# The sum of squares of the pre-norm taken over rows instead of columns, with the early loads and steps in another order

## What was changed

The squares of a row are summed by ScalarE (`accum_out`) from a second copy of x, one row of x on each partition (`x_rows`, 0.5 MB a tile); root and reciprocal are then taken on one column. A product of that column, repeated to 128 columns, with the identity spreads it over the partitions, and the normalisation reads it from PSUM. The first tile keeps squares in columns, in two halves. Five tiles of rows have places of their own, the others share one. The first eight weight panels have places of their own too. The first value job is done in two parts, the high-by-high products first; the early steps and loads are reordered. The diff, cut:

```diff
+EARLY_ROWS = [1, 3, 4, 5, 6]
+ROWS = [1] + list(range(3, NB + 1)) + [2]
...
-        def square(p):
-            for i in range(len(PIECES[p])):
-                add(("sq", p, i))
-
         def stages(p):
 
-            return [("sq", p), None, ("ss", p), ("norm", p), ("hilo", p)]
+            tiles = len(PIECES[p])
+            return [("sq", p, i) for i in range(tiles)] + [("root", p), ("norm", p), ("hilo", p)]
 
         def job_and_stage(j):
 
             stage = between.pop(0) if between else None
             self.jobs.append(j)
             add(("job", j))
-            if stage and stage[0] == "sq":
-                square(stage[1])
-            elif stage and stage[0] != "ss":
+            if stage:
                 add(stage)
+            if stage and stage[0] == "root":
+                add(("spread", stage[1]))
             add(("evac", j))
-            if stage and stage[0] == "ss":
-                job(stage)
-
-
-        square(0)
+
+
+        first = ("v", 0, 0)
+        add(("sq_columns", 0))
+        add(("root", 0))
+        add(("spread", 0))
         split(("v", 0))
-        job(("ss", 0))
         add(("norm", 0))
-        split(("v", 1))
-        square(1)
+        self.panels.append(("v", 1))
+        add(("w_hi", ("v", 1)))
         add(("hilo", 0))
-        job(("ss", 1))
+        add(("w_lo", ("v", 1)))
+        add(("sq", 1, 0))
+        add(("root", 1))
+        self.jobs.append(first)
+        add(("job_hi", first))
+        add(("spread", 1))
         add(("norm", 1))
+        add(("job", first))
+        add(("hilo", 1))
         split(("v", 2))
+        add(("evac", first))
         split(("v", 3))
-        self.jobs.append(("v", 0, 0))
-        add(("job", ("v", 0, 0)))
-        add(("hilo", 1))
-        add(("evac", ("v", 0, 0)))
         split(("k", 0))
 
-        between = [step for step in stages(2) if step] + stages(3)
-        for i, (slot, g) in enumerate([(0, 1), (1, 0), (1, 1)]):
+        between = [None] + stages(2) + stages(3)
+        for i, (slot, g) in enumerate([(1, 0), (0, 1), (1, 1)]):
             job_and_stage(("v", slot, g))
-            split(("k", i + 1))
-            if i == 0:
-                add(("rel",))
-        add(("prepare",))
+            if i < 2:
+                split(("k", i + 1))
         for j in range(PAIRS):
             job_and_stage(("k", 0, j))
-            if j == 2:
+            if j == 1:
+                split(("k", 3))
+            elif j == 2:
+                for n in range(OWN_PLACE, OWN_PLACE + WST):
+                    add(("load_w", n))
                 split_ahead()
+        add(("rel",))
...
+        def k_halves(p):
+
+            return [slice(0, KT // 2), slice(KT // 2, KT)] if p < 2 else [slice(0, KT)]
...
-        self.pool_panels = [q for q in self.panels if q[0] == "k" or q in (("v", 1), ("v", 2))]
+        self.pool_panels = [("v", 0)] + [("k", i) for i in range(PAIRS - 1)]
...
+            def load_row(t):
+                if t in EARLY_ROWS:
+                    sp.dma_start(row_tile(t), x_rows[t]).then_inc(early_row_loaded[EARLY_ROWS.index(t)], 16)
+                else:
+                    i = ROWS.index(t)
+                    if i > len(EARLY_ROWS):
+
+                        sp.wait_ge(row_squared, i)
+                    sp.dma_start(row_tile(t), x_rows[t]).then_inc(row_loaded, 16)
...
-            sp.dma_start(offs[:, :], offsets).then_inc(offsets_loaded, 16)
-            load_x(0)
+            for half, ks in enumerate(k_halves(0)):
+                sp.dma_start(xs[:, 0, ks, 0:P], x_tiles[0][:, ks, :]).then_inc(x0_loaded[half], 16)
+            sp.dma_start(ident[:, :], ident_c).then_inc(ident_loaded, 16)
             sp.dma_start(data[:, :], data_c).then_inc(consts_loaded, 16)
             load_w(0)
-            load_x(1)
             load_w(1)
-            load_w(2)
+            load_row(1)
+            sp.dma_start(xs[:, 0, :, P:2 * P], x_tiles[1]).then_inc(x1_loaded, 16)
+            for n in range(2, 7):
+                load_w(n)
+            load_row(3)
+            load_row(4)
+            load_x(2)
+            load_w(7)
+            sp.dma_start(offs[:, :], offsets).then_inc(offsets_loaded, 16)
             sp.dma_start(shp[:, :], shape_c).then_inc(shapes_loaded, 16)
             sp.dma_start(causal[:, :], causal_c).then_inc(shapes_loaded, 16)
             sp.dma_start(rel[:, :], rel_c).then_inc(shapes_loaded, 16)
+            load_row(5)
+            load_row(6)
+            load_row(7)
...
-                    elif st[0] == "hilo" and st[1] + 2 < len(PIECES):
+                    elif st[0] == "load_w":
+                        load_w(st[1])
+                    elif st[0] == "hilo" and 1 <= st[1] < len(PIECES) - 2:
                         load_x(st[1] + 2)
+                    elif st[0] == "sq" and plan.squares.index(st[1:]) >= len(EARLY_ROWS):
+
+                        at = plan.squares.index(st[1:]) + 1
+                        if at < len(ROWS):
+                            load_row(ROWS[at])
...
+                elif st[0] == "sq_columns":
+                    for half, ks in enumerate(k_halves(0)):
+                        act.wait_ge(x0_loaded[half], 16)
+                        act.activation(sq_cols[:, half, :, :].rearrange("p n k -> p k n"), xs[:, 0, ks, 0:P], ACT.Square
+                                       ).then_inc(columns_squared, 1)
                 elif st[0] == "sq":
...
-                    if i == 0:
-                        act.wait_ge(x_loaded[p % 2], 16 * sum(len(PIECES[x]) for x in range(p % 2, p + 1, 2)))
-                        if c >= 3:
-
-                            act.wait_ge(projected, plan.job_no["k", c - 2, PAIRS - 1] + 1)
-                        elif c == 2:
-
-                            act.wait_ge(eb_stored, 16)
-                            act.wait_ge(prepared, 6)
-                    act.activation(squares_of(p, i), xs[:, p % 2, :, i * P:(i + 1) * P].rearrange("p k (a n) -> p a k n", a=2),
-                                   ACT.Square).then_inc(squared, 1)
-                elif st[0] == "split" and st[1] in plan.act_hi:
...
+                    tiles = slice(PIECES[p][0], PIECES[p][-1] + 1)
+                    if p == 0:
+                        act.wait_ge(total_0, 1)
+                        src = bank[3][:, 0:1]
+                    else:
+                        act.wait_ge(row_squared, ROWS.index(PIECES[p][-1]) + 1)
+                        src = row_sums[:, tiles]
+                    act.activation(roots[:, tiles], src, ACT.Sqrt, bias=eps[:, :], scale=1.0 / D).then_inc(rooted, 1)
+                elif st[0] in ("split", "w_hi") and st[1] in plan.act_hi:
...
                     p = st[1]
                     c, cols = piece_columns(p)
-                    act.wait_ge(normed_h, KT * (p + 1))
-                    act.activation(h_of(c, 0)[:, :, cols], xs[:, p % 2, :, 0:piece_width(p)], ACT.Copy).then_inc(h_hi, 1)
+                    if c >= 3:
+
+                        act.wait_ge(projected, plan.job_no["k", c - 2, PAIRS - 1] + 1)
+                    elif c == 2:
+
+                        act.wait_ge(eb_stored, 16)
+                        act.wait_ge(prepared, 6)
+                    for ks in k_halves(p):
+                        act.wait_ge(normed_h, KT * p + ks.stop)
+                        act.activation(h_of(c, 0)[:, ks, cols], xs[:, x_buffer(p), ks, x_columns(p)], ACT.Copy).then_inc(h_hi, 1)
...
-                elif st[0] == "split" and st[1] in plan.dve_panels:
+                if st[0] == "sq_columns":
+                    for half in range(2):
+                        dve.wait_ge(columns_squared, half + 1)
+                        dve.tensor_reduce(ssq[:, half, :], sq_cols[:, half, :, :], AX.X, ALU.add).then_inc(columns_summed, 1)
+                elif st[0] == "root":
+                    p = st[1]
+                    tiles = slice(PIECES[p][0], PIECES[p][-1] + 1)
+                    dve.wait_ge(rooted, p + 1)
+                    dve.reciprocal(factors[:, tiles], roots[:, tiles]).then_inc(factored, 1)
+                elif st[0] in ("split", "w_lo") and st[1] in plan.dve_panels:
...
                     w = piece_width(p)
-                    dve.wait_ge(act_took, plan.jobs_by_act[plan.job_no["ss", p]])
-                    chain(dve.reciprocal(rms[:, 0:w], rms[:, 0:w]))
+                    if p == 0:
+                        dve.wait_ge(consts_loaded, 16)
+                        dve.wait_ge(prepared, 4)
+                    else:
+                        wait_x(dve, p)
+                    dve.wait_ge(spread, p + 1)
                     for k in range(KT):
-                        dve.scalar_tensor_tensor(out=xs[:, p % 2, k, 0:w], in0=xs[:, p % 2, k, 0:w],
-                                                 scalar=data[:, D_G + k:D_G + k + 1], in1=rms[:, 0:w],
+                        dve.scalar_tensor_tensor(out=xs[:, x_buffer(p), k, x_columns(p)], in0=xs[:, x_buffer(p), k, x_columns(p)],
```

(153 more changed lines are left out.)

67 lines of the change are left out of this document (31 added, 36 removed).

## What the kernel has to compute

```python
def rms_norm(x, g):
    return x * lax.rsqrt(jnp.mean(x * x, axis=-1, keepdims=True) + RMS_EPS) * g

# x: (1, 2048, 1024), w_in: (1024, PROJ_W)
h = rms_norm(x, g_pre)
z = jnp.einsum('bsd,dp->bsp', h, w_in) + b_in
qa, ka, va, ga, qf, kf, vf, gf, fz, ma, mb = split_columns(z)
ya = swa_sink_attention(qa, ka, va, sinks, rel_bias) * jax.nn.silu(ga)    # window of 128, 8 heads
log_f = jax.nn.log_sigmoid(fz)
yb = forgetting_attention(qf, kf, vf, log_f) * jax.nn.silu(gf)            # q.k/8 + c_t - c_s, causal, 8 heads
merged = jax.nn.sigmoid(ma) * (ya @ w_br_a) + jax.nn.sigmoid(mb) * (yb @ w_br_b)
out = x + rms_norm(merged @ w_out, g_post)
```

## The kernel as it stood

| | before |
|---|---|
| time, median of 3 runs | 421.36 us (421.32 to 430.63) |
| profiled execution, span of the slowest core | 418.9 us |
| spans of the 8 cores | 414.2 to 418.9 us |
| PE busy | 373.1 us (89%) |
| DVE busy | 310.5 us (74%) |
| ACT busy | 223.2 us (53%) |
| POOL busy | 91.9 us (22%) |
| DMA | 52.30 MB, mean 125 GB/s |

### One profiled run, no edit

The page is one execution under the profiler, slowest core; times in us unless marked ns, Lnnn a source line. Parts: engine busy times, 40 slices in busy tenths (PEclk is TensorE's granted clock), DMA queues, the critical chain, the costliest instruction groups (busy, mean ns, idle before and its releaser), DMA issues.

```text
span 418.9 us, 8562 instructions; the slowest of 8 cores (414.2 to 418.9 us)
## 1 busy us (share of the span) xinstructions
PE 373.1 (89%) x3201; PEld 289.2 (69%) x3201; DVE 310.5 (74%) x733; ACT 223.2 (53%) x497; POOL 91.9 (22%) x101
## 2 busy tenths in 40 slices
PE   0079859999999999999999998999998998899994
PEld 0057738855688557884488776989887887786661
DVE  1897898978667936675227467898899898787775
ACT  2455447273735435352226365778786797554633
POOL 0237904050403030042020003222121231100000
PEclk9998969999999999999999999999999999999998
DMA  6668341622131511101040445755445536848102
GB/s 158 203 178 252 116 139 63 203 77 75 54 99 50 152 50 52 30 24 50 0 77 8 140 144 186 237 176 173 158 152 175 166 116 209 295 120 280 55 0 101
DMA packets 31282, 52.30 MB, mean 125 GB/s; under 512 B 1770, under 2 KB 20874, under 8 KB 31242
## 3 DMA queue, kind: packets, MB, share of 16 engines
q1 hardware_dynamic: 31242, 51.76, 39.7%
HBM read 50.47 MB, written 1.28 MB: 124 GB/s over the span
## 4 chain that ended last, share of the span: by engine, by line
PE 79%; DVE 13%; ACT 3%; issue 2%; DMA 2%; SPq 0%; DVEq 0%; ACTq 0%
PE bank L1344 36%; PE bank L1337 21%; PE bank L1317 5%; PE bank L1427 4%; PE bank L1442 4%; PE bank L1380 3%; DVE x_stage L1128 3%; DMA w_stage<-w_v 2%; PE bank L1405 2%; DVE probs_t L1227 2%; DVE w_ring L1120 1%; DVE square_sums L1112 1%; PE bank L1303 1%; PE bank L1341 1%; PE bank L1407 1%
## 5 line engine op out<-in xcount | busy, mean ns | idle before, releaser
L1344 PE MATMUL bank<-h_own,w_ring 128*128 128x256 f16 (+1 forms) x792 | 93.0, 274 | 1.0 <-issue 1.0
L1344 PEld LDWEIGHTS bank<-h_own,w_ring 128*128 128x128 f16 x792 | 76.8, 98 | 12.5 <-issue 1.2
L1337 PE MATMUL bank<-wv,h_chunks 128*128 128x260 f16 x672 | 77.8, 277 | 0.0
L1344 PE MATMUL bank<-h_chunks,wk 128*128 128x512 f16 (+1 forms) x384 | 74.1, 352 | 0.0
L1337 PEld LDWEIGHTS bank<-wv,h_chunks 128*128 128x128 f16 x672 | 66.4, 99 | 10.7 <-issue 0.5
L1120 DVE SCALAR_TENSOR_TENSOR w_ring<-w_stage,w_ring 128x1024 f16<-128x1024 f32 x42 | 54.8, 1304 | 9.4 <-ACT w_ring L953 6.5
L1344 PEld LDWEIGHTS bank<-h_chunks,wk 128*128 128x128 f16 x384 | 37.5, 98 | 34.0
L1056 DVE SCALAR_TENSOR_TENSOR keys<-bank,bias,keys 64x512 f16<-64x512 f32 (+1 forms) x40 | 25.7, 643 | 30.8 <-ACT keys L892 30.1
L892 ACT ACTIVATE keys<-bank,bias 64x512 f16<-64x512 f32 (+1 forms) x40 | 23.9, 598 | 43.4 <-PE bank L1344 43.0
L819 POOL TENSOR_SCALAR w_ring<-w_stage 128x1024 f16<-128x1024 f32 x19 | 20.9, 1102 | 98.0 <-PE bank L1344 98.0
L1128 DVE SCALAR_TENSOR_TENSOR x_stage<-x_stage,data,rms 128x256 f32<-128x256 f32 (+1 forms) x80 | 39.5, 565 | 0.4
(11 more groups left out here) (152 smaller groups left out, 616.0 us busy)
## 6 DMA issues: line engine op xcount, KB each, us to landing
w_stage<-w_p SPq DMA_DIRECT2D x46, 512.0 KB, 3.6
x_stage<-x_tiles SPq DMA_DIRECT2D x17, 512.0 KB, 5.3
c_row<-forget_c SPq DMA_DIRECT2D x8, 576.0 KB, 4.9
w_out_stage<-w_p SPq DMA_DIRECT2D x8, 512.0 KB, 6.2
c_row<-forget_c SPq DMA_DIRECT2D x8, 448.0 KB, 4.8
w_stage<-w_v SPq DMA_DIRECT2D x4, 520.0 KB, 9.6
x_own<-x_own SPq DMA_DIRECT2D x1, 1024.0 KB, 11.9
out<-result_rows SPq DMA_DIRECT2D x4, 256.0 KB, 2.1
```

The lines of the kernel that those rows point to most:

```text
L1337: ins = pe.matmul(dst[:, 0:2 * VP], h_of(c, a)[:, k, t * P:(t + 1) * P], wv16[:, b, k, 2 * g * VP:2 * (g + 1) * VP], **flags)
L1344: ins = pe.matmul(dst[:, 0:n_cols], w[a][:, k, :], h_of(c, b)[:, k, 0:n_cols], **flags)
```

## On the chip

Change in run time: +6.5%.

| | before | changed |
|---|---|---|
| time, median | 421.36 us | 448.72 us (446.85 to 450.67) |
| ratio to before | 1 | 1.0649, 95% interval 1.0609 to 1.0688 |
| span of the slowest core, profiled | 418.9 us | 444.2 us |
| mean granted TensorE clock, dies | 0.987, 0.986 | 0.966, 0.968 |

The changed kernel is 6.5% slower, 27.3 us.

A forecast was written before the change was run, and what follows sets the result against it. The prediction took the first 58 us as bound by operand preparation on VectorE and the DMA, not by TensorE. Opening the wide stretch 12.5 us earlier, with nothing more gained, gave 421.4 - 12.5 = 408.9, so 409 us, range 403 to 416.

The forecast's parts named there:

- the start: Before the wide stretch of projections: it opens at about 46 us instead of 58.5, 12.5 us earlier.
- The first product: At the kernel's start: first product at about 15 us instead of 22.5, starting on high parts alone.
- the value jobs: In the start, after the first product: the value jobs end at about 33 us.
- the key jobs: In the start, after the value jobs: four key jobs, 10.8 us in all, end at about 44 us.
- its inputs, 46 us at 176 GB/s: Ahead of the wide stretch: about 8 MB of inputs take 46 us at the earlier mean rate, less if the queue runs fuller.
- Taking reductions and wide reciprocals off VectorE: In the first 58 us: row sums come with ScalarE's square; before, reductions for two tiles took 3.69 us.
- From there TensorE is full ... some tenths are lost to waits for rows: From the wide stretch on: spreading products cost what summing products cost, nothing more is gained, some tenths are lost.
- its strongest way to the other side: Later rows, single buffer: ScalarE stands up to 2.5 us at 12 rows, 30 us, about 439; slower by over 2%: 0.07.

## Afterwards

### Why the prediction was wrong

The prediction said 409 us, faster by 12.4 (a start 12.5 us shorter, and nothing behind it). The kernel took 448.7, slower by 27.3 (ratio 1.0649, interval 1.0609 to 1.0688).

**The main cause.** The rows of all tiles but the first few share one place in SBUF, so the load of a row can be issued only when ScalarE has squared the row before it, and it lands 5.7 us after its issue (median of 12). ScalarE waited 27.6 us for rows, in five waits; root, reciprocal and the product that spreads the factor hang on them; and that product stands in the program order of TensorE, which therefore stood up to 5.1 us at a time in the later chunks and then ran its next products at a lower clock. With a second place for these rows as the only edit, the changed kernel took 428.6 us, 20.1 less. The second cause is an order of loads. Weight panel 8, the ninth to be loaded, was issued at 44 us behind a load that waited for VectorE, and ScalarE stood 13.6 us for it. With the loads of panels 8 to 10 moved ahead of that one as the only edit, the kernel took 439.9 us, 8.8 less (3 to 15 by the interval), and with both edits 419.6, 9.0 less than with the second place alone. Together the two give 29.1 us, a little more than the loss.

**Right in sum, in part by luck: the start.** The forecast let the first wide stretch of projections open at about 46 us instead of 58.5, and it opened at 47.1. The first product began at 14.4, forecast about 15. Behind it two misses cancelled: the value jobs (the products for the values of the first two tiles) ended at 30.2, forecast 33, and the key jobs took 13.3 us, to 43.6, forecast 10.8, to 44, as TensorE stood 2.1 us for the last weight panel of the keys. The forecast then let the stretch wait for its inputs, 46 us at 176 GB/s; the transfers ran at 305 GB/s from 10 to 40 us, and what held it was 2.8 us of register reads. Taking reductions and wide reciprocals off VectorE did what was said: they fell from 47.0 to 3.0 us.

**Wrong: "From there TensorE is full ... some tenths are lost to waits for rows".** This is the step that failed. The stretch behind the opening took 37.4 us more than before, 26.4 of it in seven gaps and most of the rest in slower products behind them. The forecast had priced the very mechanism, as its strongest way to the other side: one buffer, a landing of 5.3 us against a job of 2.7, up to 2.5 us at each of 12 rows, 30 in all, about 439 us. That was right in kind, and its sum came near ScalarE's 27.6 us by luck: there were five waits, not 12, and they were up to 8.5 us long. Its chance of 0.07 was too low, and its term in the sum, some tenths, had no price behind it. It looked at the row alone. A row's load also stands behind other loads in SyncE's program, two of x (1 MB) among them: in four of the five cases it was issued 0.9 to 4.2 us after its place had come free. And nothing stood in the forecast for the clock, which was at half speed for a time behind the gaps of 7.9, 5.6, 5.1 and 3.2 us.

**Not seen: what else the start moved.** The forecast named only the transfers for the first jobs of the second chunk, not the one panel behind them that ScalarE needs in order. Nor did it see two small moves of the diff that cost nothing at the old place: the reads of seven offset registers, from the idle start to behind the key jobs (2.7 to 3.7 us of idle TensorE), and the preparation of tiles 5 and 6 (piece 3), two jobs later (a gap of 5.6 us). With both causes of the loss taken away the kernel was still only 0.4% faster than before. With the two squares of pieces 2 and 3 merged into one step each it stayed at 420.2 us, since the gap only moved; with panel 8 split behind the root of piece 3 as well it took 414.6 (one execution); and with the registers read at the start too the slowest core at the full clock ended 2.6 us earlier still, which makes about 412 by estimate. So some 9 of the 12.5 us forecast from the start could be had once the waits behind the start were gone.

**What is not the cause.** The traffic of the later rows: without 11 of their 12 loads, and else the same as the kernel of 419.6 us, it took 419.4 and 420.2. What the five early rows (2.6 MB) cost is not shown. The new products: those that spread the factors take 7.9 us of TensorE against 6.8 for the summing products before, and they stand in the kernel of 419.6 us too.

### What to carry to other kernels

A gain at the start is worth only what no later wait takes back: follow each operand that the engines' programs ask for next, in order, until the saving has passed the last of them. A buffer with one place puts the whole landing of its load, with the queue in front of it, between two uses, so compare that with the distance between the uses, and in a program order shared by several producers count every engine that stands behind the wait. A load goes into the issuing engine's program ahead of any load that waits for an engine, if its own place is free.

### What the runs showed that was not expected

- The normalisation, with its factor in PSUM instead of SBUF, got faster: 476 ns instead of 561 for the 128x256 pieces, 344 instead of 575 for the 128x128 ones (means over all pieces of both kernels). The groups by form, of before (0 to 240 us), then of the changed kernel (0 to 262 us):

```profile
L1128 DVE SCALAR_TENSOR_TENSOR x_stage<-x_stage,data,rms 128x256 f32<-128x256 f32 x56 | 27.4, 561 | 0.2
...
L1128 DVE SCALAR_TENSOR_TENSOR x_stage<-x_stage,data,rms 128x128 f32<-128x128 f32 x24 | 12.1, 575 | 0.1
```

```profile
L1248 DVE SCALAR_TENSOR_TENSOR x_stage<-x_stage,data,bank 128x256 f32<-128x256 f32 x56 | 22.6, 476 | 2.2 <-PE bank L1438 2.0
...
L1248 DVE SCALAR_TENSOR_TENSOR x_stage<-x_stage,data,bank 128x128 f32<-128x128 f32 x24 | 6.5, 344 | 2.1 <-PE bank L1438 2.0
```

No run here isolates the reason.

- With no early load held back the transfers were full from 10 to 40 us: 305 GB/s at a share of 1.01, against 209 GB/s at 0.71 before. The forecast had put its inputs at 176 GB/s. The rows of windows (busy by engine, PEclk, DMA share, GB/s), before and changed:

```profile
10.00:40.00 30.00, 16.62 (x100) 11.74 (x100) 24.76 (x32) 14.31 (x19) 13.07 (x9) 0.94 0.71 209
...
10.00:40.00 30.00, 24.04 (x176) 19.11 (x176) 19.27 (x47) 19.18 (x30) 13.03 (x8) 1.00 1.01 305
```

- Seven register reads by TensorE, 0.3 us each in the trace, started 0.7 us apart, from 41.5 to 45.8 us. The products of the last key job ran beside them until 43.6, and TensorE stood 2.8 us for the rest.
